# A gather step of two experts for 64 tokens instead of one expert for 128, with 128x64 products in alternate halves of the accumulator

**Trace summary.** One profiled execution on the slowest core, in us unless ns is written; L12 is line 12 of the kernel. 1 busy time (PEld: TensorE's weight loads), 2 busy tenths in 40 slices (PEclk: granted clock), 3 DMA queues, 4 the chain that ended last, 5 costly groups with the idle time before them and its releaser, 6 DMA issues.

```text
span 1598.4 us, 14842 instructions
## 1 busy us (share of the span) xinstructions
PE 1425.1 (89%) x4442; PEld 707.4 (44%) x4442; DVE 979.6 (61%) x2484; ACT 667.0 (42%) x1854; POOL 659.0 (41%) x535
## 2 busy tenths in 40 slices
PE   7999998999995899799987899999989889797776
PEld 6655544455541334343352445345435345242222
DVE  1319574867784667553456756566556778777744
ACT  1516352544543345242343534344344455444433
POOL 1003343444552343333445443323334545556673
PEclk9999998999998999999999999999999999999999
DMA  7417999999999999999999999999999999999996
GB/s 311 162 57 291 421 385 367 421 422 421 420 421 422 421 422 418 421 418 420 421 420 421 400 402 421 422 421 379 423 421 420 422 420 415 422 421 421 422 422 286
DMA packets 89728, 625.79 MB, mean 392 GB/s; under 512 B 9888, under 2 KB 12592, under 8 KB 14256
## 3 DMA queue, kind: packets, MB, share of 16 engines
q0 software_dynamic: 73728, 536.90, 81.3%
q1 hardware_dynamic: 15744, 87.66, 13.5%
q10 hardware_dynamic: 176, 0.28, 0.0%
HBM read 623.76 MB, written 1.05 MB: 391 GB/s over the span
## 4 chain that ended last, share of the span: by engine, by line
PE 50%; DMA 30%; DVE 8%; ACT 5%; issue 4%; POOL 3%; SPq 0%; POOLq 0%; DVEq 0%; ACTq 0%
DMA ring<-in_peer_uv,experts 29%; PE acc L1677 28%; PE work L1438 6%; PE work L1421 5%; DVE ring L1314 4%; POOL ring L741 3%; PE work L1410 3%; PE acc L1640 2%; PE acc L1452 1%; ACT diag L945 1%; PE work L1523 1%; PE work L1531 1%; ACT gelus L943 1%; ACT L942 1%; DMA weights<-in_peer_w_q 1%
## 5 line engine op out<-in xcount | busy, mean ns | idle before, releaser
L1677 PE MATMUL acc<-ring,diag 128*128 128x512 f32 x2048 | 973.1, 610 | 144.9 <-ACT diag L945 143.9
L741 POOL DMA_INDIRECT ring<-in_peer_uv,experts x512 | 649.5, 1268 | 843.0 <-PE acc L1677 692.1
L1314 DVE CUSTOM_DVE_ANT_0 ring<-ring,h 128x1024 f32<-128x1024 f32 x512 | 624.2, 1225 | 444.5 <-DMA ring<-in_peer_uv,experts 436.0
L1677 PEld LDWEIGHTS acc<-ring,diag 128*128 128x128 f32 x2048 | 369.5, 192 | 663.9 <-issue 343.0
L942 ACT ACTIVATE gelus<-dots 128x1 f32<-128x1 f32 x512 | 103.0, 201 | 671.2 <-DVE dots L1314 670.2
L945 ACT ACTIVATE diag<-ident,gelus 128x128 f32<-128x128 f32 x512 | 205.5, 401 | 16.7
L943 ACT ACTIVATE gelus<-gelus,gates 128x1 f32<-128x1 f32 x512 | 150.8, 295 | 16.6
L1421 PE MATMUL work<-weights,hT 128*128 128x512 f32 x144 | 69.0, 602 | 0.0
L1438 PE MATMUL work<-hT,weights 128*128 128x128 f32 x448 | 58.3, 280 | 8.0 <-issue 8.0
L1438 PEld LDWEIGHTS work<-hT,weights 128*128 128x128 f32 x448 | 56.0, 197 | 15.9 <-issue 15.9
L942 ACT ACT_TABLE_LOAD x40 | 51.3, 1283 | 0.7
(11 more groups left out here) (264 smaller groups left out, 1001.2 us busy)
## 6 DMA issues: line engine op xcount, KB each, us to landing
weights<-in_c_w_in SPq DMA_DIRECT2D x15, 1024.0 KB, 10.5
ring<-in_peer_uv,experts POOLq DMA_INDIRECT x512, 14.7
weights<-in_peer_w_q SPq DMA_DIRECT2D x8, 1024.0 KB, 9.4
weights<-in_ab_w_in SPq DMA_DIRECT2D x6, 1024.0 KB, 8.1
mixT<-in_c_w_in SPq DMA_DIRECT2D x6, 1024.0 KB, 9.4
more<-in_c_w_in SPq DMA_DIRECT2D x6, 1024.0 KB, 10.0
weights<-in_c_w_out SPq DMA_DIRECT2D x6, 1024.0 KB, 9.3
more<-in_peer_w_q SPq DMA_DIRECT2D x5, 1024.0 KB, 9.4
```

What stands on the lines that cost most here:

```text
L741: pool.indirect_dma_start(ring[:, t % SLOTS, :], None, uv_rows, bass.IndirectOffsetOnAxis(ap=experts[:, b, step:step + 1], axis=0))\
L1314: nc.vector.tensor_tensor_reduce(out=ring[:, k, 0:D], in0=ring[:, k, 0:D], in1=h[:, b, :], scale=1.0, scalar=0.0, op0=ALU.mult, op1=ALU.ad ...
L1677: last = nc.tensor.matmul(acc[2 * b + n][:, :], diag[:, k, :], ring[:, k, D + n * CH:D + (n + 1) * CH], start=False, stop=True, skip_group ...
```

**Timings so far.**

| | before |
|---|---|
| time, median of 3 | 1600.18 us |
| span of the profiled execution | 1598.4 us |
| PE busy | 1425.1 us (89%) |
| DVE busy | 979.6 us (61%) |
| ACT busy | 667.0 us (42%) |
| POOL busy | 659.0 us (41%) |
| moved by DMA | 625.79 MB, mean 392 GB/s |
| of which software-dynamic queue (the gathers) | 536.90 MB, 81.3% of 16 engines' span |

**Computes.**

```python
def peer(h, w_q, subkeys, u_tab, v_tab):
    ...
    best_s, pos = lax.top_k(cand_s, PEER_TOPK)          # 16 of 256 candidates, per head and token
    idx = jnp.take_along_axis(cand_i, pos, axis=-1)
    gate = jax.nn.softmax(best_s, axis=-1)
    ...
    def expert_block(args):                             # a block of 128 tokens, 128 experts each
        xi, ii, gi = args
        u_sel = u_tab[ii]
        act = jax.nn.gelu(jnp.einsum('td,tkd->tk', xi, u_sel).astype(jnp.float32), approximate=False)
        w = (gi * act).astype(v_tab.dtype)
        return jnp.einsum('tk,tkd->td', w, v_tab[ii])
```

**Modification.** A step now holds two experts for 64 tokens: partitions 0 to 63 have one expert of these tokens, partitions 64 to 127 another. Even steps serve the low 64 tokens, odd steps the high 64. The norm is held twice, once with each half of the tokens on both halves of the partitions (`SPREAD`, three copies on ScalarE). A step's product is 128x64 into one half of the accumulator's partitions; TensorE takes two steps together and alternates between the halves. The experts' and gates' columns are written by four small operations per head instead of one. The ring has seven slots, and `qz`, `state` and `early_scores` get other rooms.

```diff
-SLOTS = 8
+SLOTS = 7
+HALF = P // 2
-N_MASKS = 14
+N_MASKS = 17
...
+ (at + 7, ("SPREAD", b))         # layer 1, after HTAKE of the norm ffn1
+ (62, ("SPREAD", 1))             # layer 0, block 1, after HTAKE of ffn0
+ ("SPREAD", 0)                   # layer 0, block 0, right after DTAKE of the first head
...
-        h = sb("h", [P, NBLK, D])
+        hs = sb("hs", [P, NBLK, 2, D])
+        h = hs[:, :, 0, :]
-        diag = sb("diag", [P, SLOTS, P])
+        diag = sb("diag", [P, SLOTS, HALF])
+        state_room = sb("state_room", [P, 768])
+        pair_ident = sb("pair_ident", [P, HALF])
-        qz = slots(14)...
-        state = slots(15)[:, 0:768]...
+        qz = hs[:, 1, 1, :]...
+        state = state_room[:, :]...
-        early_scores = [diag[:, 6 * hd:6 * hd + 2, :]... for hd in range(2)]
+        early_scores = [queries[:, 2, 2 * hd * NK:2 * (hd + 1) * NK] for hd in range(2)]
...
 POOL, gathers
-                        elif t == 7:
-                            n = BANKS["GLAREAD", 1]
-                            pool.wait_ge(full[n % WB], n // WB + 1)
...
 ACT
+                elif kind == "SPREAD":
+                    b = args[0]
+                    low, high = slice(0, HALF), slice(HALF, P)
+                    nc.scalar.activation(hs[low, b, 1, :], hs[high, b, 0, :], ACT.Copy)
+                    link(nc.scalar.activation(hs[high, b, 1, :], hs[high, b, 0, :], ACT.Copy))
+                    nc.scalar.activation(hs[high, b, 0, :], hs[low, b, 0, :], ACT.Copy).then_inc(h_spread, 1)
...
-                        nc.scalar.activation(diag[:, k, :], ident[:, :], ACT.Copy, scale=gelus[:, k:k + 1])\
+                        nc.scalar.activation(diag[:, k, :], pair_ident[:, :], ACT.Copy, scale=gelus[:, k:k + 1])\
                             .then_inc(diag_ready, 1)
...
 DVE, experts of a head (the gates likewise)
-                nc.vector.tensor_tensor(head_of(experts, b, hd), picked[:, 0, :], picked[:, 1, :], ALU.add)
+                for rows in range(2):
+                    own = slice(rows * HALF, (rows + 1) * HALF)
+                    for half in range(2):
+                        taken = slice(half * TOPK // 2, (half + 1) * TOPK // 2)
+                        last = nc.vector.tensor_tensor(step_columns(experts, b, hd, rows, half), picked[own, 0, taken],
+                                                       picked[own, 1, taken], ALU.add)
...
 DVE, dots
-                            out=ring[:, k, 0:D], in0=ring[:, k, 0:D], in1=h[:, b, :], scale=1.0, scalar=0.0,
+                            out=ring[:, k, 0:D], in0=ring[:, k, 0:D], in1=hs[:, b, step % 2, :], scale=1.0, scalar=0.0,
...
 PE
-                    for step in range(i0, i1):
-                        pe.wait_ge(diag_ready, first_step(layer, b) + step + 1)
-                        k = (first_step(layer, b) + step) % SLOTS
+                    for step in range(i0 // 2 * 2, i1 // 2 * 2, 2):
+                        t = first_step(layer, b) + step
+                        pe.wait_ge(diag_ready, t + 2)
                         for n in range(2):
-                            last = nc.tensor.matmul(acc[2 * b + n][:, :], diag[:, k, :],
-                                                    ring[:, k, D + n * CH:D + (n + 1) * CH],
-                                                    start=False, stop=True, skip_group_check=True)
...
-                        last.then_inc(rows_used, 1)
+                            for rows in range(2):
+                                k = (t + rows) % SLOTS
+                                last = nc.tensor.matmul(acc[2 * b + n][rows * HALF:(rows + 1) * HALF, :], diag[:, k, :],
+                                                        ring[:, k, D + n * CH:D + (n + 1) * CH],
+                                                        start=False, stop=True, skip_group_check=True)
+                                if n == 1:
+                                    last.then_inc(rows_used, 1)
```

More of the change, by code:

```diff
@@ L191, in trunk_for @@
     at = steps[-1] + 1
-    out += normed(at + 1, "ffn1", b) + [(at + 4, ("TRANSPOSE", (b,), "ffn1")), (at + 5, ("HTAKE", (b,), "ffn1"))]
+    out += normed(at + 1, "ffn1", b) + [(at + 4, ("TRANSPOSE", (b,), "ffn1")), (at + 5, ("HTAKE", (b,), "ffn1")), (at + 7, ("SPREAD", b))]
     return sorted(out + projected(at + 5, 1, b, 0, 1.5) + ranked(at + 14, 1, b, 0), key=lambda entry: entry[0])
@@ L216, in parts_of_layer0 @@
     out += [(53, ("OADD", 1))] + normed(54, "ffn0", 1)
-    out += [(59, ("TRANSPOSE", (1,), "ffn0")), (60, ("HTAKE", (1,), "ffn0"))]
+    out += [(59, ("TRANSPOSE", (1,), "ffn0")), (60, ("HTAKE", (1,), "ffn0")), (62, ("SPREAD", 1))]
     return (out + projected(5, 0, 0, 1) + ranked(16, 0, 0, 2, 1.2) + ranked(25, 0, 0, 3, 2)
@@ L238 @@
            ("TRANSPOSE", (0,), "ffn0"), ("HTAKE", (0,), "ffn0")]
-        + scored(0, 0, 0, (0,)) + [("DTAKE", 0, 0, 0, (0,)), ("STICKZ", 4), ("STICKZ", 5), ("QPROD", *SECOND), ("QMORE", *SECOND, 1),
+        + scored(0, 0, 0, (0,)) + [("DTAKE", 0, 0, 0, (0,)), ("SPREAD", 0), ("STICKZ", 4), ("STICKZ", 5), ("QPROD", *SECOND), ("QMORE", *SECOND, 1),
                                    ("SOFT", 2, 3, 4, 5)]
@@ L421, in trunk @@
         gsum = sb("gsum", [P, 2])
+        gate = sb("gate", [P, TOPK])
         experts = sb("experts", [P, NBLK, NE], i32)
@@ L467, in trunk @@
         v_sb = spatialT[:, :, :].rearrange("p a b -> p (a b)").rearrange("p (b n) -> p b n", b=NBLK)
-        qz = slots(14).rearrange("p (j t) -> p j t", t=T)
-        state = slots(15)[:, 0:768].rearrange("p (c j t) -> p c j t", c=3, j=2)
+        qz = hs[:, 1, 1, :].rearrange("p (j t) -> p j t", t=T)
+        state = state_room[:, :].rearrange("p (c j t) -> p c j t", c=3, j=2)
         scT = more_rows[:, 0:D].rearrange("p (b j t) -> p b j t", b=NBLK, j=GH)
@@ L472, in trunk @@
         za, t1, la, bc = (keysT[:, 4 * k:4 * k + 4, :].rearrange("p a n -> p (a n)") for k in range(4))
-        early_scores = [diag[:, 6 * hd:6 * hd + 2, :].rearrange("p a n -> p (a n)") for hd in range(2)]
+        early_scores = [queries[:, 2, 2 * hd * NK:2 * (hd + 1) * NK] for hd in range(2)]
         eb, enb, edec = (z[:, k * CH:(k + 1) * CH] for k in range(3))
@@ L499, in trunk @@
         h_ready = sem("h_ready")
+        h_spread = sem("h_spread")
         act_link = sem("act_link")
@@ L555, in score_rows, with step_columns @@
             return rows[:, 2 * hd * NK:2 * (hd + n) * NK]
-        def head_of(tile, b, hd):
-            return tile[:, b, hd * TOPK:(hd + 1) * TOPK]
+        def step_columns(tile, b, hd, rows, half):
+            return tile[half * HALF:(half + 1) * HALF, b, hd * TOPK + rows:(hd + 1) * TOPK:2]
         def halves(bank, n=2):
@@ L685, in _ @@
             assert made[0] == IDENT_MASKS
-            for tile, value in ((suffix, -1.0), (before, 1.0), (beyond, 0.0), (resets, 1.0)):
+            for tile, value in ((suffix, -1.0), (before, 1.0), (beyond, 0.0), (resets, 1.0), (pair_ident[:, :], 0.0)):
                 after(pool.memset(tile, value))
@@ L701, in _ @@
                                      pattern=[[0, T // GC], [1, GC]], channel_multiplier=0))
+            for half in range(2):
+                pool.wait_ge(masks, made[0])
+                after(pool.affine_select(out=pair_ident[:, :], in_=pair_ident[:, :], compare_op=ALU.not_equal, fill=1.0,
+                                         base=-half * HALF, pattern=[[-1, HALF]], channel_multiplier=1))
             after(pool.iota(digits[:, :], pattern=[[1, TOPK]], base=0, channel_multiplier=0,
@@ L934, in _ @@
                     act.wait_ge(gate_shifted, 1 + IDS_ORDER[tuple(args)])
-                    g = head_of(gates, args[1], args[2])
-                    nc.scalar.activation(g, g, ACT.Exp).then_inc(gate_exp, 1)
+                    nc.scalar.activation(gate[:, :], gate[:, :], ACT.Exp).then_inc(gate_exp, 1)
+                elif kind == "SPREAD":
[4 more added lines that the diff above has]
+                    nc.scalar.activation(hs[high, b, 0, :], hs[low, b, 0, :], ACT.Copy).then_inc(h_spread, 1)
                 elif kind == "GATHER":
@@ L1206, in expert_ids, with gate_shift @@
                                              ALU.mult, ALU.add))
[L1207 to L1212, removed]
+                for rows in range(2):
+                    own = slice(rows * HALF, (rows + 1) * HALF)
+                    for half in range(2):
+                        taken = slice(half * TOPK // 2, (half + 1) * TOPK // 2)
+                        last = nc.vector.tensor_tensor(step_columns(experts, b, hd, rows, half), picked[own, 0, taken],
+                                                       picked[own, 1, taken], ALU.add)
+                last.then_inc(experts_ready, 1)
+            def gate_shift():
+                nc.vector.tensor_tensor(gate[:, :], best[:, :], best[:, 0:1].to_broadcast([P, TOPK]),
                                         ALU.subtract).then_inc(gate_shifted, 1)
             def gate_norm(layer, b, hd):
```

(30 more changed lines are left out.)

**Effect.** Slower: a run takes 1.7% more time than it did.

The kernel after takes 1629.13 us (median of 4, 1623.93 to 1630.98) against 1601.34 us of the kernel before on the same occasions: ratio of the means 1.0167, 95% interval 1.0148 to 1.0186. It is 1.7% slower, and outside the predicted range. The profiled execution took 1628.57 us, its span is 1626.8 us.

What follows compares the result with a forecast made beforehand. The prediction took the DMA engines to bound the gathers. It counted 12.6 us won where TensorE held rows back, less 2 us for norm copies and about 1 us for the end and seventh slot: net 9.6, 1591 us, range 1584 to 1603.

Steps and rivals of the forecast that it cites:

- The DMA engines set the time, and the same 512 lots are moved: In the gathers: DMA share 1.01 at 421 GB/s, 2.49 us a step; none of that time can go.
- The halves overlap, a pair takes about 2.2 us instead of 3.44: TensorE's products for two steps, with 512 columns: about 2.2 us expected instead of 3.44.
- 12.6 us come back where TensorE kept the rows from flowing: Slow-rate stretches at 200 to 280, 880 to 960 and 1080 to 1140 us: 12.6 us won in sum.
- the 5 us counted there: From 200 to 280 us: 8.6 us short of 421 GB/s, partly a wait for weights; 5 us counted back.
- the other 7.6 us: Stretches 880 to 960 and 1080 to 1140 us: at 421 GB/s they would end 3.8 and 3.8 us earlier.
- 2 us for the three copies ahead of the first gathers: Norm copies on ScalarE before the first gathers: about 1 us each, 2 us counted on the path as a cost.
- The additional small VectorE operations hide behind the rows: VectorE's added small operations during the gathers: hidden behind the row transfers, no cost counted.
- About 1 us for the end and for the seventh slot: Last two steps finishing together, and the ring at seven slots: about 1 us of cost for both.
- The slower way: seven slots released in pairs run dry, 1613 us: Ring at TensorE stalls: slots run dry, nothing won and 3 us lost, ending at 1613 us; chance of slower 0.15.
- four stretches: Stretches where TensorE stalls and the ring may run dry: 2.5 us lost in each of four.

**Why the prediction was wrong.**

The prediction was 1591 us, a gain of 9.6; measured were 1629.13 us against 1601.34, a ratio of 1.0167 (1.0148 to 1.0186). **The main cause:** TensorE takes two steps together, so the first step of a pair keeps its slot of the ring until the next step has landed too and its dot and diagonal are done, and with seven slots too few transfers are then left in flight: the DMA engines, which set the time, run dry at stalls. From 880 to 960 us they moved 372 GB/s instead of 401, with slices of 2 us at 41 and 0. It needs both. With eight slots (the norm held once to make room, without the copies, so that half of the dots use another token's norm) the pairs took 1600.56 us, ratio 0.9996. With seven slots and single steps the changed kernel took 1602.24 us, ratio 1.0012. The old kernel with seven slots took 1604.66 us, ratio 1.0023; with seven slots and pairs 1669.5 us, ratio 1.0419. From 880 to 960 us the old kernel with both moved 370 GB/s, the changed one with eight slots 405, and with single steps 405.

The traces tell how much room each has. At 421 GB/s a step of 1.05 MB takes 2.49 us, so a slot comes round every 7 x 2.49 = 17.4 us, or 8 x 2.49 = 19.9. What the slot is held after landing must come off, and the rest is the lead of a transfer, from issue to landing. In the chain of waits of the changed kernel the hold is 1.23 us of VectorE, 0.87 of ScalarE (0.21 + 0.30 + 0.36), 1.94 to 3.73 of TensorE and 0.70 until the next issue. The first step of a pair waits 2.49 us more, or longer where VectorE has other work between the two: 7.2 to 9.0 us, which leaves 8.4 to 10.2. The second does not wait so, but its slot is issued 1.25 us after the first's: 6.0 to 7.8 us, which leaves 9.6 to 11.4. These are estimates; the median measured over both is 10.4. Here are the leads of the kernels whose traces were read:

| step and slots | lead, median us | clock | us |
|---|---|---|---|
| old, single, 8 (before) | 14.7 | 0.985 | 1601.34 |
| halves, pairs, 8 (norm held once) | 12.5 | 0.868 | 1600.56 |
| halves, single, 7 | 12.4 | 0.979 | 1602.24 |
| halves, pairs, 7 (after) | 10.4 | 0.869 | 1629.13 |
| the same, steps' products in the other order | 10.1 | 0.888 | 1623.37 |
| the same as after, with filler | 9.9 | 0.931 | 1652.91 |
| old, pairs, 7 | 9.6 | 0.965 | 1669.5 |

The shortest transfer takes 5.4 us from issue to landing in the changed kernel and 5.6 with eight slots. What the lead exceeds that by, 5.0 and 6.9 us, is an estimate of what a stall may last before the DMA engines run short. Time follows the lead, apart from the two rows at 10.4 and 10.1 us, and not the clock.

Point by point:

- *The DMA engines set the time, and the same 512 lots are moved.* Right, and it is why the loss shows as holes in the rate, down to 0 GB/s, and not as work on an engine.
- *The halves overlap, a pair takes about 2.2 us instead of 3.44.* Right: 1.94 us at full clock in TensorE's timeline, though the order of the products in the program is not what it hangs on (with one step's products ahead of the other's it is 1.94 us too). The Trainium skill, "TensorEngine Tiling (Array Packing)", section "Theoretical Speedup", gives up to twice the speed where a dimension is 64 or less. The trace agrees: 3.44 / 1.94 = 1.77.
- *12.6 us come back where TensorE kept the rows from flowing.* Only in part in the changed kernel: from 200 to 280 us its rates are 386 and 409 GB/s where they were 385 and 367, some 4 of the 5 us counted there. But from 880 to 960 us it is 372 where it was 401, and from 1080 to 1140 us 380 where it was 394, so the other 7.6 us turned into a loss. With pairs and eight slots the rates rise where it was forecast: 415 and 422 GB/s in the two halves of 200 to 280 us (385 and 367 before), 405 and 408 in the two later stretches, together some 8.1 + 2.8 us. Other windows give it back: 271 GB/s instead of 293 from 120 to 160 us, 414 from 280 to 600 us, 419 to 880 us, 416 from 1300 to 1520 us, together 10.2 us. So even with its slot the faster product, taken in pairs, was worth nothing here.
- *2 us for the three copies ahead of the first gathers.* About right: they stand in the chain with 1.05, 1.06 and 1.06 us, and the gathers' first product in the chain starts at 160.51 us instead of 158.26. That the copies alone make this difference was not tested.
- *The additional small VectorE operations hide behind the rows.* Right as far as the runs show: with all of them, but single steps, the changed kernel took 1602.24 us.
- *About 1 us for the end and for the seventh slot.* **This is the step that failed.** The end costs nothing (9.6 us from the last landing to the end, in both kernels), but the slot and the pairs together cost 34.8 us of DMA time from 280 to 1520 us (the rates summed over that stretch, against those before). The prediction gave no working for this term. The time from issue to landing was the reserve against stalls, and the change took it from 14.7 to 10.4 us.
- *The slower way: seven slots released in pairs run dry, 1613 us.* The mechanism was right, so what was named as the rival came true; it had the price of four stretches, 10 us, which was too small, and a chance of 0.15 at most. Of the seven windows from 280 to 1520 us the rate is lower in six.

The clock was not in the prediction. TensorE's granted clock fell from 0.985 to 0.869 as its busy share fell from 89% to 71%, and a pair that takes 1.94 us at full clock (2.4 GHz) takes up to 3.73 where it is at the lower level, 1.2 GHz (granted clock 0.50 from 487.5 to 491 us). The Trainium skill, "TensorE: Matmul & The Clock Gate", part "The HAM clock gate", has the clock follow how busy the engine has been. The two kernels agree with that. The clock alone is not the cause of the loss: with eight slots it is 0.868 and the time is that of before; in the old step with pairs it is 0.965 and the time is the longest. Whether the slower pairs add some of the 28 us with seven slots is open. Two experiments were meant to tell. With the pair's products in the other order the halves still overlapped and the clock was 0.888 (1623.37 us); with extra products ahead of each pair the clock rose to 0.931, but these took 402.2 us of TensorE themselves (1652.91 us).

Open too is what opens the holes that stay with pairs and eight slots. One of them, with 131, 44 and 71 GB/s in three slices of 1.5 us about 533 us, is almost as large as that of the changed kernel at the same place: from 500 to 560 us the means are 388 and 385 GB/s, with seven slots and single steps 400, before 421.

**What to carry to other kernels.**

Where transfers bound a kernel, read the ring of buffers as a loop: buffers x time of a transfer, less the time that each is held after landing, is the lead; here it could go from 14.7 to 12.5 us without a loss, and at 10.4 the kernel was 1.7% slower, with stretches in which the DMA engines ran dry. Handling buffers in pairs lengthens the hold of the first by a whole step at least, so it has to be paid with a buffer, and not to take one away. Ask also whether the pair is needed: with single steps the halves still overlapped in places. A shorter product on an engine that isn't the limit bought nothing here by itself.

**What the hardware showed beyond that.**

- Two steps' 128x64 products took 1.94 us whether the program has them alternate between the halves or gives both products of one half first (the changed kernel with the order of the pair's products swapped: 1623.37 us in all). With steps taken singly, one step's 4 records take 1.93 us, and the 8 records of two steps in a row take 1.94 us in places (at 538.63 us; the changed kernel with single steps, 1602.24 us in all). So neither the alternation nor the pair is needed for the overlap. What sets the order in which the halves run is open.
- Six extra products ahead of each wait for a pair, each a 64x64 block of zeros times 128 columns (3072 records, 402.2 us), came with a mean granted clock of 0.931 instead of 0.869 (1652.91 us in all).
